# A hybrid attention and expert layer on one core: the first group's meta matmuls go ahead of the keys

## The chip, the core and the metric

The program runs on one core of a Trainium2 chip. The engines named here are PE (TensorE: matmuls, with weight loads on a row of their own, PEld), DVE (VectorE), ACT (ScalarE), POOL (GpSimd) and SP (SyncE, which here only issues DMAs). Each engine takes its instructions in the order of its own program and waits on semaphores. The metric is the device time of one launch in microseconds (us); of several runs the median is given.

## The reference, cut to what matters

There are 512 tokens with 1024 features. Sixteen learned meta tokens are put in front of them as extra keys and values, and their own outputs are dropped.

```python
h = concat([meta, x]); hn = rms_norm(h, attn_norm)
dq, dk, dv, sq, sk, sv = split(hn @ w_in)          # 1024 x 3072
a_out = rms_norm(diff_attention(dq, dk, dv), diff_norm)    # 4 heads, softmax minus lam * softmax
s_out = rms_norm(stick_breaking(sq, sk, sv), sb_norm)      # 8 heads, a cumulative product over keys
h = h + concat([a_out, s_out]) @ w_out
h = h + hier_moe(rms_norm(h, ffn_norm))            # 16 experts, 2 per token
return rms_norm(h, final_norm)[16:]
```

## The kernel before

The program has three parts: the input projection interleaved with attention (to about 300 us of the trace), routing (to about 340 us), and the sixteen experts with the final sum. The change lies in the first part, below 72 us.

**The projection's outputs.** The heads are cut into four groups; 0 and 1 hold stick-breaking heads, 2 and 3 the others. A group's projection is a list of outputs, made by `projection_outputs` (kept as `OUTS`) and numbered `o`: two of values (`v`), four of keys (`k`), two of queries (`q`) and one, `vm`, for the values of the sixteen meta tokens. Each output is summed in one of two PSUM banks, `PJ[:, o % 2]`. A bank is free for output `o` when output `o - 2` has been copied out of it ("emptied"): `v` and `vm` by ACT, `k` and `q` by DVE. PE counts finished outputs in the semaphore `proj_ps`, the copies are counted in `proj_act` and `proj_dve`.

**A weight piece.** A group reads three pieces of `w_in`, 1 MB each: its values (also read by `vm`), its keys and its queries. SP loads them into a ring of six slots. ACT rounds a piece to `w_hi` and DVE takes the remainder `w_lo`; a product is three matmuls (lines 1732 to 1734), a pair of halves at a time. `vm` reads the raw piece instead of the halves, so the slot of a values piece may be loaded again only when `w_lo` is there and `vm` is done (`wait_slot`, line 621).

**The meta values.** `vm` is eight matmuls (line 1786) that write four strips of 32 PSUM partitions, four partial sums. ACT copies the bank to `meta_strips` (line 994). `move_meta` issues three small DMAs on ACT's queue (line 1000) that bring strips 1 to 3 to partitions 0 to 15. `add_meta` on DVE waits for them, scales and adds the four in four small operations (lines 1353 and 1356) into `v_meta`, and counts `meta_ok`.

**The order of the work.** `timeline` writes out a list of events, and every engine walks through the same list, doing its own part of each event: `("step", o, s)` is a slice of a projection output, `("score", u)` the scores of a unit `u` (a head and a block of 128 queries), `("turn", u)` the transposes of its weights, `("mix", u)` the products with the values. Units of stick-breaking heads come in pairs: the scores of both are done with the even one, and the mix of both with the odd one. The steps of the next group's projection are laid between the units of the present group. Group 0's steps have no attention beside them; the first score follows the last of them. In `OUTS`, `vm` stands behind the values in groups 1 to 3, and behind the queries in group 0.

**What waits for what at the first unit.** `score` on PE waits, for the first unit of a group, for the last queries and the last keys to be emptied. `mix` waits for the turned weights, and for the first pair of a group also for the meta sum:

```python
pe.wait_ge(turned_ok, 2 * (u + 1))
if u in (UNITS_OF_GROUP[g], UNITS_OF_GROUP[g] + 1):
    pe.wait_ge(meta_ok, g + 1)
```

ACT's part of a score is two sigmoids (lines 1081 and 1082), DVE's a scan (line 1378), POOL's a product (line 826).

**The start.** Ahead of the keys of group 0 PE multiplies a small table for the attention bias (lines 1838 and 1839) and then spreads the tokens' inverse norms over all partitions (`replicate_rstd`, lines 1830 and 1833), for which it waits until ACT has them all (`rstd_ok`).

Of the kernel before, what the change touches and what calls it, by code (L numbers as in the profile page):

```python
# [80 lines left out]
def projection_outputs():  # L81

    outs = []
    for g in range(4):
        meta = [(g, "vm", 0)]
        outs += [(g, "v", 0), (g, "v", 1)] + meta * (g > 0)

        outs += [(g, "k", i) for i in range(4)]
        outs += [(g, "q", 0), (g, "q", 1)] + meta * (g == 0)
    return outs  # L90


OUTS = projection_outputs()
ON_ACT = {"v", "vm"}
STEPS_OF = {"q": 8, "k": 4, "v": 8, "vm": 2}
PIECE_OF = {"v": 0, "vm": 0, "k": 1, "q": 2}
# [120 lines left out]
def hybrid_layer(nc, x, meta_tokens, rel_table, attn_norm, w_in, lambda_q1, lambda_k1, lambda_q2, lambda_k2,  # L217
# [17 lines left out]
    with ExitStack() as ctx:  # L235
# [332 lines left out]
        def wait_used(eng, n):  # L568

            if n < IN_PIECES:  # L570
                outs_of = [o for o, (g, kind, _) in enumerate(OUTS) if kind != "vm" and 3 * g + PIECE_OF[kind] == n]
                eng.wait_ge(proj_ps, outs_of[-1] + 1)
            elif n < HEAD_PIECES:
                eng.wait_ge(wout_ps, TT * (n - IN_PIECES + 1))
            else:
                eng.wait_ge(piece_used, 2 * (n - HEAD_PIECES + 1))
# [344 lines left out]
        def _(act):  # L921
# [107 lines left out]
            for ev in EVENTS:  # L1029
                if ev[0] == "step":  # L1030
# [9 lines left out]
                        split_hi(BEGINS[o] + 1, (s // 3,))  # L1040
                    if s == STEPS_OF[kind] - 1:
                        empty(o)
                        if g > 0 and (kind, i) == ("k", 0):
                            move_meta(g)
                elif ev[0] in ("split_sb", "mturn"):
                    mixed_copy(ev[1])
# [16 lines left out]
                elif ev[0] == "score":  # L1063
# [14 lines left out]
                    if sbk:  # L1078
                        act.wait_ge(score_ps, n + 1)
                        z = score_tile(n, t)  # L1080
                        act.activation(work_a[:, u % 2, off:KEYS], z, ACT.Sigmoid, scale=-1.0).then_inc(score_act, 1)  # L1081
                        act.activation(work_b[:, u % 2, off:KEYS], z, ACT.Sigmoid).then_inc(score_act, 1)
                        if u == 0:
                            move_meta(0)
                    else:
                        for m, buf in enumerate((work_a, work_b)):

                            act.wait_ge(score_dve, 2 * (u - UNITS_OF_GROUP[2]) + m + 1)
                            act.activation(buf[:, u % 2, off:KEYS], buf[:, u % 2, off:KEYS], ACT.Exp,
                                           bias=row_ext[:, u % 2, m:m + 1], scale=-1.0,  # L1090
                                           accum_out=row_sum[:, u % 2, m:m + 1]).then_inc(exp_ok, 1)
# [182 lines left out]
        def _(dve):  # L1274
# [151 lines left out]
            for ev in EVENTS:  # L1426
                if ev[0] == "step":
# [2 lines left out]
                        split_lo(BEGINS[o] + 1, (s // 3,))  # L1430
                    if s == STEPS_OF[OUTS[o][1]] - 1:
                        empty(o)
                        if OUTS[o][0] > 0 and OUTS[o][1:] == ("k", 3):
                            add_meta(OUTS[o][0])
                elif ev[0] in ("split_sb", "mturn"):
                    mixed_rest(ev[1])
# [17 lines left out]
                                      ALU.mult).then_inc(head_ok, 1)  # L1454
                elif ev[0] == "score":
                    score(ev[1])
                    if ev[1] == 1:
                        add_meta(0)
                    if ev[1] == 4:
                        dve.wait_ge(ld_logit, 16 * 3)  # L1460
                        dve.tensor_tensor(w_logit[:, :, :], w_logit[:, :, :], ffn_col[:, :].unsqueeze(2).to_broadcast(
# [265 lines left out]
        def _(pe):  # L1727
# [24 lines left out]
            def wait_emptied(o):  # L1752
                pe.wait_ge(proj_act if OUTS[o][1] in ON_ACT else proj_dve, emptied_count(o))
# [99 lines left out]
            def score(u):  # L1853
# [5 lines left out]
                if u == UNITS_OF_GROUP[g]:  # L1859
                    wait_emptied(OUTS.index((g, "q", 1)))  # L1860
                    wait_emptied(OUTS.index((g, "k", 3)))

                maps = [(0, (head % 4) // 2), (HD, (head % 4) // 2)] if sbk else [(0, head % 2), (HD, head % 2)]
                if u == 0:
# [38 lines left out]
            def mix(u):  # L1903
                sbk, head, t = UNITS[u]
                g = group_of(UNITS[u])
                pe.wait_ge(turned_ok, 2 * (u + 1))
                if u in (UNITS_OF_GROUP[g], UNITS_OF_GROUP[g] + 1):
                    pe.wait_ge(meta_ok, g + 1)
                if u >= 2:
                    pe.wait_ge(mix_ok, mixes_before(u))  # L1910
                for b in range(t + 2):
# [300 lines left out]
```

## Time and profile before

| what | us |
|---|---|
| median of three runs (lowest, highest) | 638.86 (638.42, 639.66) |
| the profiled execution, its own time | 637.67 |
| its span, first to last instruction | 636.1 |
| PE busy in the span | 610.6 (96%) |
| mean granted TensorE clock | 0.987 of full |

The profiled execution is one of the fast ones of its kind and has about 1.6 us outside its span. In the profile a time is counted from the start of the span. A row of the engine timeline gives start, duration, engine, line of the kernel, operation, output and inputs, and in brackets how long the engine had stood idle and what ended that. Ends of matmuls are modelled and overlap, so the distance between starts is the better measure of PE.

### The profile page before, as it was taken

The numbers are of one execution on the slowest core, as the hardware profiler recorded it, in microseconds if no ns is written. First come the engines' busy times: TensorE is split into PE (matmuls) and PEld (weight loads), VectorE is DVE, ScalarE is ACT, GpSimd is POOL, SyncE is SP. The second block draws the span as 40 slices with busy tenths as digits, with TensorE's granted clock in tenths as the row PEclk, the third lists the DMA queues.
The fourth block names the chain that finished last, engine by engine and source line by source line (L and its number), as shares of the span: only waits on it lengthen the run. The fifth ranks groups of instructions, "written<-read, shape, count | busy, mean of one in ns | idle before, by whom it ended". The sixth has DMA issues, their size and how long they took to land.

```text
span 636.1 us, 10697 instructions
## 1 busy us (share of the span) xinstructions
PE 610.6 (96%) x3620; PEld 500.6 (79%) x3620; DVE 457.5 (72%) x647; ACT 420.2 (66%) x752; POOL 103.6 (16%) x157
## 2 busy tenths in 40 slices
PE   8899899999999999999899999999999999999994
PEld 7798697878778877788797888888888888888751
DVE  5442456335544557656878999999999999999957
ACT  6823345554576565556437888888888888888735
POOL 5310323221200000000152110011111111000044
PEclk9999899999999999999999999999999999999998
DMA  8924591023004232019579999999999999999247
GB/s 303 250 87 144 190 330 40 1 91 112 2 2 148 72 116 68 1 67 395 202 219 265 397 400 398 397 399 400 400 400 399 396 395 398 400 400 405 100 156 273
DMA packets 67957, 152.95 MB, mean 240 GB/s; under 512 B 3828, under 2 KB 16348, under 8 KB 67920
## 3 DMA queue, kind: packets, MB, share of 16 engines
q1 hardware_dynamic: 58544, 121.71, 53.0%
q0 software_dynamic: 8976, 30.54, 13.1%
q8 instruction: 23, 0.38, 0.2%
q10 hardware_dynamic: 400, 0.20, 0.1%
q14 instruction: 14, 0.11, 0.1%
HBM read 135.96 MB, written 17.62 MB: 241 GB/s over the span
## 4 chain that ended last, share of the span: by engine, by line
PE 87%; DVE 6%; ACT 3%; DMA 2%; issue 2%; SPq 0%; POOL 0%; DVEq 0%; ACTq 0%
PE S L1732 13%; PE S L1734 13%; PE S L1733 13%; PE PJ L1732 9%; PE PJ L1734 8%; PE PJ L1733 8%; PE S L1875 3%; PE PJ L2046 2%; PE S L2177 2%; PE PO L1917 2%; PE TX L1897 2%; PE PO L1921 2%; PE S L1797 1%; DMA h<-in_x_dram 1%; DMA rows<-rows 1%
## 5 line engine op out<-in xcount | busy, mean ns | idle before, releaser
L1732 PE MATMUL S<-w_hi,act_hi 128*128 128x512 f32 x384 | 152.6, 397 | 2.5 <-DVE act_lo L1616 1.1
L1734 PE MATMUL S<-w_hi,act_lo 128*128 128x512 f32 x384 | 150.0, 391 | 0.0
L1733 PE MATMUL S<-w_lo,act_hi 128*128 128x512 f32 x384 | 149.6, 390 | 0.0
L1638 DVE TENSOR_TENSOR w_lo<-raw,w_hi 128x1024 fp32r<-128x1024 f32 x90 | 108.8, 1224 | 7.3 <-ACT w_hi L1201 3.0
L1201 ACT ACTIVATE w_hi<-raw 128x1024 fp32r<-128x1024 f32 x90 | 95.4, 1060 | 19.1 <-PE S L1734 19.1
L1732 PEld LDWEIGHTS S<-w_hi,act_hi 128*128 128x128 f32 x384 | 72.2, 188 | 17.2 <-issue 2.0
L1734 PEld LDWEIGHTS S<-w_hi,act_lo 128*128 128x128 f32 x384 | 72.1, 188 | 15.3
L1733 PEld LDWEIGHTS S<-w_lo,act_hi 128*128 128x128 f32 x384 | 72.3, 188 | 13.9
L1287 DVE TENSOR_TENSOR w_lo<-raw,w_hi 128x1024 fp32r<-128x1024 f32 x40 | 52.5, 1331 | 24.2 <-ACT w_hi L946 23.9
L1732 PE MATMUL PJ<-w_hi,act_hi 128*128 128x256 f32 (+1 forms) x192 | 66.6, 347 | 0.3
L1732 PE MATMUL PJ<-act_hi,w_hi 128*128 128x264 f32 (+1 forms) x192 | 66.6, 347 | 0.0
L1733 PE MATMUL PJ<-act_lo,w_hi 128*128 128x264 f32 (+1 forms) x192 | 62.0, 323 | 0.0
L1734 PE MATMUL PJ<-act_hi,w_lo 128*128 128x264 f32 (+1 forms) x192 | 62.0, 323 | 0.0
L1378 DVE TENSOR_TENSOR_SCAN attn_buf<-attn_buf 128x144 f32<-128x144 f32 (+3 forms) x32 | 27.3, 855 | 47.7 <-ACT attn_buf L1081 47.7
L1733 PE MATMUL PJ<-w_lo,act_hi 128*128 128x256 f32 (+1 forms) x192 | 61.6, 321 | 0.0
L1734 PE MATMUL PJ<-w_hi,act_lo 128*128 128x256 f32 (+1 forms) x192 | 61.5, 320 | 0.0
L1201 ACT ACTIVATE w_hi<-attn_buf 128x1024 fp32r<-128x1024 f32 x44 | 46.7, 1062 | 11.1 <-PE S L1734 11.1
L1638 DVE TENSOR_TENSOR w_lo<-attn_buf,w_hi 128x1024 fp32r<-128x1024 f32 x44 | 51.2, 1220 | 0.0
L946 ACT ACTIVATE w_hi<-raw 128x1024 fp32r<-128x1024 f32 x40 | 41.4, 1064 | 14.0 <-PE PJ L1734 9.9
L850 POOL DMA_DIRECT2D slot_rows<-rows x15 | 8.8, 587 | 241.0 <-DVE rows L1623 241.0
L826 POOL TENSOR_TENSOR attn_buf<-attn_buf 128x144 f32<-128x144 f32 (+3 forms) x32 | 27.1, 847 | 108.6 <-DVE attn_buf L1378 108.6
L1732 PEld LDWEIGHTS PJ<-w_hi,act_hi 128*128 128x128 f32 x192 | 36.6, 190 | 8.2 <-issue 4.5
(276 smaller groups left out, 1085.7 us busy)
## 6 DMA issues: line engine op xcount, KB each, us to landing
raw<-in_w_down_dram SPq DMA_DIRECT2D x31, 1024.0 KB, 14.4
attn_buf<-in_w_gate_dram SPq DMA_DIRECT2D x16, 1024.0 KB, 14.7
raw<-in_w_in_dram SPq DMA_DIRECT2D x11, 1024.0 KB, 11.3
raw<-in_w_gate_dram SPq DMA_DIRECT2D x9, 1024.0 KB, 13.1
raw<-in_w_up_dram SPq DMA_DIRECT2D x9, 1024.0 KB, 12.9
attn_buf<-in_w_up_dram SPq DMA_DIRECT2D x8, 1024.0 KB, 14.4
v_buf<-in_w_up_dram SPq DMA_DIRECT2D x8, 1024.0 KB, 13.9
slot_rows<-rows POOLq DMA_DIRECT2D x15, 512.0 KB, 7.1
```

Source lines behind the costliest of these rows:

```text
L826: pool.tensor_tensor(work_a[:, u % 2, off:KEYS], work_b[:, u % 2, off:KEYS], stick[:, u % 2, off + 1:KEYS + 1], ALU.mult).then_inc(weight_ ...
L946: act.activation(w_hi[:, 2 * (n % 2) + half, :], raw_half(n, half), ACT.Copy).then_inc(piece_hi, 1)
L1201: act.activation(w_hi[:, 2 * (n % 2) + half, :], raw_half(m, half), ACT.Copy).then_inc(piece_hi, 1)
L1287: dve.tensor_tensor(w_lo[:, b, :], raw_half(n, half), w_hi[:, b, :].bitcast(F32), ALU.subtract).then_inc(piece_lo, 1)
L1378: dve.tensor_tensor_scan(stick[:, u % 2, off:KEYS][:, ::-1], keep, keep, 1.0, ALU.mult, ALU.bypass).then_inc(stick_ok, 1)
L1638: dve.tensor_tensor(w_lo[:, b, :], raw_half(m, half), w_hi[:, b, :].bitcast(F32), ALU.subtract).then_inc(piece_lo, 1)
L1732: pe.matmul(dst, lh, rh, start=start, stop=False)
L1733: pe.matmul(dst, lh, rl, start=False, stop=False)
L1734: return pe.matmul(dst, ll, rh, start=False, stop=stop)
L1875: last = pe.matmul(score_tile(n + m, t)[:, c], q_t[r:r + HD, g % 2, b, P * t:P * t + P], k_t[r:r + HD, g % 2, b, c], start=True, stop=not ...
L1897: pe.transpose(TX[:, P * b:P * b + P], w[:, META + P * b:META + P * b + P], ident[:, :])
L1917: last = pe.matmul(PO[HD * i:HD * i + HD, 0:P], values[:, c:c + HD], turned[:, i, at], start=(b == 0), stop=(b == t + 1))
```

## The change: what it does

In `OUTS` of group 0, `vm` moves from behind the queries to behind the values, as in the other groups. `move_meta(0)` on ACT moves from behind the first sigmoids to behind the first keys; `add_meta(0)` on DVE from behind the second unit's scan to behind the last keys. PE's wait for `meta_ok` moves, in all four groups, from the first mixes to the first scores. With `vm` as output 2 the numbers of the outputs behind it in group 0 rise by one, and with them the bank that each uses; two special cases for `vm` fall away.

```diff
     for g in range(4):
-        meta = [(g, "vm", 0)]
-        outs += [(g, "v", 0), (g, "v", 1)] + meta * (g > 0)
+        outs += [(g, "v", 0), (g, "v", 1), (g, "vm", 0)]
 
         outs += [(g, "k", i) for i in range(4)]
-        outs += [(g, "q", 0), (g, "q", 1)] + meta * (g == 0)
+        outs += [(g, "q", 0), (g, "q", 1)]
...
-                outs_of = [o for o, (g, kind, _) in enumerate(OUTS) if kind != "vm" and 3 * g + PIECE_OF[kind] == n]
+                outs_of = [o for o, (g, kind, _) in enumerate(OUTS) if 3 * g + PIECE_OF[kind] == n]
...
-                        if g > 0 and (kind, i) == ("k", 0):
+                        if (kind, i) == ("k", 0):
                             move_meta(g)
...
-                        if u == 0:
-                            move_meta(0)
...
-                        if OUTS[o][0] > 0 and OUTS[o][1:] == ("k", 3):
+                        if OUTS[o][1:] == ("k", 3):
                             add_meta(OUTS[o][0])
...
-                    if ev[1] == 1:
-                        add_meta(0)
...
                 if u == UNITS_OF_GROUP[g]:
                     wait_emptied(OUTS.index((g, "q", 1)))
                     wait_emptied(OUTS.index((g, "k", 3)))
+                    pe.wait_ge(meta_ok, g + 1)
...
-                if u in (UNITS_OF_GROUP[g], UNITS_OF_GROUP[g] + 1):
-                    pe.wait_ge(meta_ok, g + 1)
```

On PE, behind the values of group 0 and the bias table, the rows before are these (`ident,rstd` is the spreading of the inverse norms, `act_hi,w_hi 128x264` the first of the keys):

```order
L1838 MATMUL TX<-attn_buf,rel_sb 4x512 [waits ld_onehot]
L1839 MATMUL PO<-attn_buf,rel_sb 4x143
L1830 MATMUL S<-ident,rstd 128x16 [waits turn_lo,rstd_ok]
L1833 MATMUL S<-ident,rstd 128x128 x4
L1732 MATMUL PJ<-act_hi,w_hi 128x264 [waits piece_lo,piece_hi,proj_act]
```

and these with the change, where lines have moved up by five (`raw,at_slot` are the eight meta matmuls):

```order
L1833 MATMUL TX<-attn_buf,rel_sb 4x512 [waits ld_onehot]
L1834 MATMUL PO<-attn_buf,rel_sb 4x143
L1781 MATMUL PJ<-raw,at_slot 32x256 [waits meta_x_ok,proj_act,turn_lo]
L1781 MATMUL PJ<-raw,at_slot 32x256 x7
L1825 MATMUL S<-ident,rstd 128x16 [waits turn_lo,rstd_ok]
L1828 MATMUL S<-ident,rstd 128x128 x4
L1727 MATMUL PJ<-act_hi,w_hi 128x264 [waits piece_lo,piece_hi,proj_act]
```

The meta matmuls now stand ahead of the wait for the inverse norms. At the other end of group 0's projection PE has before, between the last of the queries and the first scores (`S<-pool_buf`):

```order
L1734 MATMUL PJ<-act_hi,w_lo 128x512
L1786 MATMUL PJ<-raw,at_slot 32x256 [waits meta_x_ok,proj_dve]
L1786 MATMUL PJ<-raw,at_slot 32x256 x7
L1875 MATMUL S<-pool_buf 128x144 [waits consts,proj_dve]
L1875 MATMUL S<-pool_buf 128x144
```

and with the change:

```order
L1729 MATMUL PJ<-act_hi,w_lo 128x512
L1871 MATMUL S<-pool_buf 128x144 [waits meta_ok,consts,proj_dve]
L1871 MATMUL S<-pool_buf 128x144
```

Nothing stands between the queries and the scores any more, and the scores wait for the meta sum too. On DVE, from the last two keys on, the rows before are (`w_lo` the split of a piece, `pool_buf<-PJ,gain` keys and queries emptied, `rows<-rows,rstd` and `v_meta` the meta sum, `attn_buf<-attn_buf` the scans):

```order
L1340 TENSOR_TENSOR pool_buf<-PJ,gain 128x264 [waits proj_ps] x3
L1287 TENSOR_TENSOR w_lo<-raw,w_hi 128x1024 [waits piece_hi] x2
L1333 SCALAR_TENSOR_TENSOR pool_buf<-PJ,gain 128x512 [waits proj_ps] x2
L1375 SCALAR_TENSOR_TENSOR lam_s<-lam_s 128x1 [waits lam_exp,consts,score_act]
L1378 SCALAR_TENSOR_TENSOR attn_buf<-attn_buf 128x144
L1287 TENSOR_TENSOR w_lo<-raw,w_hi 128x1024 [waits piece_hi]
L1378 SCALAR_TENSOR_TENSOR attn_buf<-attn_buf 128x144 [waits score_act]
L1353 TENSOR_SCALAR rows<-rows,rstd 16x256 [waits rstd_ok,consts,meta_moved]
L1356 SCALAR_TENSOR_TENSOR rows<-rows,rstd 16x256 [waits dve_chain] x2
L1356 SCALAR_TENSOR_TENSOR v_meta<-rows,rstd 16x256 [waits dve_chain]
L1287 TENSOR_TENSOR w_lo<-raw,w_hi 128x1024 [waits piece_hi]
L1378 SCALAR_TENSOR_TENSOR attn_buf<-attn_buf 128x272 [waits weight_pool,score_act] x2
```

and with the change:

```order
L1337 TENSOR_TENSOR pool_buf<-PJ,gain 128x264 [waits proj_ps] x3
L1350 TENSOR_SCALAR rows<-rows,rstd 16x256 [waits rstd_ok,consts,meta_moved]
L1353 SCALAR_TENSOR_TENSOR rows<-rows,rstd 16x256 [waits dve_chain] x2
L1353 SCALAR_TENSOR_TENSOR v_meta<-rows,rstd 16x256 [waits dve_chain]
L1284 TENSOR_TENSOR w_lo<-raw,w_hi 128x1024 [waits piece_hi] x2
L1330 SCALAR_TENSOR_TENSOR pool_buf<-PJ,gain 128x512 [waits proj_ps] x2
L1372 SCALAR_TENSOR_TENSOR lam_s<-lam_s 128x1 [waits lam_exp,consts,score_act]
L1375 SCALAR_TENSOR_TENSOR attn_buf<-attn_buf 128x144
L1284 TENSOR_TENSOR w_lo<-raw,w_hi 128x1024 [waits piece_hi]
L1375 SCALAR_TENSOR_TENSOR attn_buf<-attn_buf 128x144 [waits score_act]
L1284 TENSOR_TENSOR w_lo<-raw,w_hi 128x1024 [waits piece_hi]
L1375 SCALAR_TENSOR_TENSOR attn_buf<-attn_buf 128x272 [waits weight_pool,score_act] x2
```

The meta sum has left the scans of the first pairs and stands ahead of the split of the next piece and of the queries.

## Rows read from the trace of the kernel before

**Rows 1.** The page's strip of the span in 40 slices: TensorE's granted clock, tenths.

```profile
PEclk9999899999999999999999999999999999999998
```

**Rows 2.** PE's timeline, 54 to 72 us: meta matmuls, scores, mix, transposes, next scores.

```profile
54.39 1.07 PE L1786 MATMUL PJ<-raw,at_slot 128*32 128x256 f32 x16
55.39 0.52 PE L1875 MATMUL S<-pool_buf 64*128 64x144 f32 x4
...
66.23 0.44 PE L1917 MATMUL PO<-attn_buf,v_buf 128*64 128x128 f32 x4 [2.04 <-DVE v_meta L1356]
...
68.98 0.69 PE L1897 MATMUL TX<-ident,attn_buf 128*128 128x128 f32 x2 [0.30 <-POOL attn_buf L826]
...
71.32 0.94 PE L1875 MATMUL S<-pool_buf 64*128 64x400 f32 x4
```

**Rows 3.** The chain that ended last, 58 to 68 us (start, us, what).

```profile
58.37 5.82 DMA rows<-rows
...
64.22 0.35 DVE rows L1353
...
66.01 1.21 DVE w_lo L1287
```

**Rows 4.** Stretches: time, busy us of PE, PEld, DVE, ACT, POOL, granted clock, DMA.

```profile
26.10:28.60 2.50, 0.00 (x1) 0.00 (x0) 0.89 (x2) 2.34 (x9) 0.56 (x1) 1.00 1.09 331
28.60:32.40 3.80, 3.76 (x18) 3.77 (x19) 0.00 (x0) 2.20 (x4) 0.57 (x1) 0.55 0.34 108
...
64.00:70.00 6.00, 3.66 (x21) 2.79 (x20) 4.14 (x7) 1.30 (x6) 2.05 (x3) 0.72 0.63 219
...
316.00:320.00 4.00, 4.00 (x25) 4.00 (x25) 3.73 (x13) 1.49 (x2) 1.14 (x1) 0.61 0.14 30
...
336.00:340.00 4.00, 2.84 (x14) 1.91 (x12) 1.71 (x2) 2.95 (x4) 2.36 (x3) 1.00 1.02 171
```

**Rows 5.** PE's timeline around the inverse norms: bias table, inverse norms, first of the keys.

```profile
25.70 0.40 PE L1839 MATMUL PO<-attn_buf,rel_sb 32*4 32x143 f32 x2
28.64 0.36 PE L1830 MATMUL S<-ident,rstd 16*128 16x16 f32 x2 [2.54 <-issue]
...
30.63 0.57 PE L1732 MATMUL PJ<-act_hi,w_hi 128*128 128x264 f32 x1
```

**Rows 6.** DVE's timeline: meta input, last keys, a piece's split, last queries.

```profile
25.29 0.42 DVE L1308 TENSOR_TENSOR at_slot<-act_hi,act_lo 128x256 f32<-128x256 f32 x1
...
43.38 0.43 DVE L1340 TENSOR_TENSOR pool_buf<-PJ,gain 128x264 f32<-128x264 f32 x1 [2.51 <-PE PJ L1734]
44.53 2.36 DVE L1287 TENSOR_TENSOR w_lo<-raw,w_hi 128x1024 fp32r<-128x1024 f32 x2 [0.72 <-ACT w_hi L946]
...
54.50 0.69 DVE L1333 SCALAR_TENSOR_TENSOR pool_buf<-PJ,gain 128x512 f32<-128x512 f32 x1 [4.87 <-PE PJ L1734]
```

**Rows 7.** ACT's timeline: second values emptied, split of group 1's values, strips' DMAs.

```profile
28.57 0.84 ACT L989 ACTIVATE v_buf<-PJ,rstd 128x256 f32<-128x256 f32 x2
...
43.44 2.01 ACT L946 ACTIVATE w_hi<-raw 128x1024 fp32r<-128x1024 f32 x2 [9.92 <-PE PJ L1734]
...
56.25 2.10 ACTq L1000 DMA_DIRECT2D rows<-rows  x2
```

**Rows 8.** PE's timeline in group 1: the same mix, and the scores behind it.

```profile
127.41 0.44 PE L1917 MATMUL PO<-attn_buf,v_buf 128*64 128x128 f32 x4
...
130.65 0.61 PE L1875 MATMUL S<-pool_buf 64*128 64x400 f32 x2
```

**Rows 9.** SP's timeline, 20 to 72 us: the loads behind the meta matmuls.

```profile
55.58 3.26 SPq L604 DMA_DIRECT2D raw<-in_w_in_dram  x3
```

**Rows 10.** The strips' DMAs in group 0 (tile `rows`), issue to landing.

```profile
DMA to landing us min/median/max: 5.8/6.3/6.7
```

**Rows 11.** PE's waits, 300 to 340 us: total, times, longest.

```profile
PE TX L2036 <- DVE at_slot L1543: 1.8, 2, 1.4
PE TX L2054 <- DVE pool_buf L1612: 0.9, 1, 0.9
```

## The prediction, made before the changed kernel was run

> **What bounds the kernel now.** I read the page first: PE is busy 610.6 of 636.1 us, so what counts is what stands on PE's own path. The strip of its granted clock shows full speed nearly everywhere; between its first slices and the routing the dips are small, and two lie in the part that the change touches [rows 1]. Then I read PE's timeline there. At the first mix PE stands idle for 2.04 us, and what ended the wait is `v_meta` [rows 2]. The chain of waits says why: the strips' third DMA leaves at 58.37 and takes 5.82 us, the four small additions on DVE start at 64.22, and the split that stands behind them on DVE starts at 66.01, so the additions take 1.8 us [rows 3]. The idle time is not the whole price. From 64 to 70 the mean granted clock is 0.72 [rows 4]: after the idle time the matmuls ran at 1.2 instead of 2.4 GHz. There is a second such place: PE idles for 2.54 us up to 28.64, where it waits for the inverse norms [rows 5], and in the 3.8 us behind it the clock is 0.55 on average [rows 4].
>
> **The change part by part.**
>
> *The wait at the first mix goes.* The meta sum is now ready long before. The meta matmuls need their input, which DVE has at 25.29 + 0.42 = 25.71 [rows 6], and PE reaches them at 25.70 + 0.40 = 26.1 [rows 5]. They last about 1.0 us, the distance from 54.39 to the scores at 55.39 [rows 2], so they end near 27.1. ACT copies their bank behind the second values (28.57 + 0.84 = 29.4 [rows 7]), before about 30. `move_meta` then stands behind the split of the queries' piece, after which ACT idles 9.92 us up to 43.44, so from 33.5 [rows 7]. Issuing the first two DMAs takes 2.1 us [rows 7]; the third starts near 35.6, and with the longest landing of the three before, 6.7 us [rows 10], all strips are there by 42.3. DVE reaches the additions at 43.38 + 0.43 = 43.81 [rows 6]. So they don't wait, and end at 45.6.
>
> What this gives is read from the same piece of work later on. From the first mix to the next row of scores the program needs 71.32 - 66.23 = 5.09 us [rows 2], with the slow clock and a wait of 0.30 for POOL in it. In group 1 the same mix and the same 18 projection matmuls and three transposes need 130.65 - 127.41 = 3.24 us [rows 8]. That is 1.85 us more than needed, and with the idle time 2.04 + 1.85 = **3.89 us**. The wait for POOL goes too: its scan stood on DVE behind the split that started at 66.01 [rows 3], held up by the additions. Bounds: 2.04 if the slow stretch stays for another reason, 3.89 otherwise; I take 3.89, as nothing else in these rows idles PE there.
>
> *The meta matmuls leave the end of the projection.* That is 1.0 us of PE, but it lay beside other work: DVE empties the last queries from 54.50 to 55.19 [rows 6], and the scores wait for that as well. They started at 55.39 [rows 2]; now they can start between 55.2 and 55.4. Gain 0 to 0.2, I take **0.1**. Uncovered, PE now idles for about 0.8 us there.
>
> *Their new place costs nothing on PE.* They fill 1.0 us of the 2.54 us in which PE waits for ACT's last inverse norm [rows 5]; ACT's work up to that point doesn't change. 1.54 us of idle time are left. The first keys now wait for the second values to be emptied instead of the first, at 29.4 [rows 7]; they started at 30.63 [rows 5], and even at full clock, with the 1.99 us from 28.64 to 30.63 halved, they would start at 29.6. The copy of the strips on ACT lies ahead of a wait for PE and is hidden, too.
>
> *Whether the clock still falls at 28.6* is the term I can't read. At most it gives back the slow stretch: 0.55 over 3.8 us means that 3.4 us ran at half clock [rows 4], which is 1.7 us. At least it gives nothing. The clock fell after idle times of 2.54 and 2.04 us; behind the two waits of together 1.8 us, the longer 1.4, just ahead of 316 us, it was 0.61 [rows 4, 11]. It did not fall from 336 to 340, with PE idle for 4.00 - 2.84 = 1.16 us and a longest wait of 0.9 [rows 4, 11]. The single wait of 1.54 is nearest to the one of 1.4, so I take **0** and keep 1.7 as the other end.
>
> *DVE, ACT and SP.* On DVE the additions now stand ahead of a split of 2.36 us and the two emptyings of 0.69 us [rows 6]; 45.6 + 2.36 + 0.69 ends at 48.7 at the earliest, well ahead of the last queries at 54.50. The strips have 5.8 us of slack in this: landed as late as 49.6, with 1.8 + 2.36 + 0.69 + 0.69 behind them, they would still not move the scores. On ACT three DMA issues leave the place between the first sigmoids and the next split, where they held up ACT; that work is now earlier, and nothing is added to PE's path. On SP the slot of the first piece is free as soon as the meta matmuls end: the loads that started at 55.58 [rows 9] start, two of them, near 27 us, and the third when its slot is split. They then run beside the strips' DMAs, as they did before, so I keep 6.7 us for those.
>
> *The wait for `meta_ok` at the scores* is free in all groups: DVE does the additions ahead of emptying the last queries, for which the scores wait already.
>
> *Sum.* 637.67 - 3.89 - 0.1 = 633.7 us against the profiled execution; the runs' median lies 1.19 us above that execution, so I forecast 638.86 - 4.0 = **634.9 us**. Behind this stretch PE is nearly always busy, and later loads and splits hang on PE's own progress, so I expect the whole of it to arrive at the end.
>
> **The rivals.**
>
> 1. *The clock no longer falls at 28.6.* The meta matmuls then keep PE busy enough. 634.9 - 1.7 = 633.2 us. For it speaks the quiet stretch with 1.16 us of idle time, against it the wait of 1.4 us [rows 4, 11].
>
> 2. *The clock falls ahead of the first scores instead.* The 1.0 us of matmuls taken away there leaves PE idle for 0.8 us, and a slow stretch like the others costs 1.7 us: 636.6 us. Against it: the wait of 0.9 us in 336 to 340 us left the clock at 1.00 [rows 4, 11]. The Trainium skill speaks for this rival ("TensorE: Matmul & The Clock Gate", section "What's actually happening"): the default state is the throttled one, and activity releases it, so matmuls that fill a gap have a worth of their own. By that rule the sum would come out at this rival's 636.6 us, by the row at 634.9.
>
> 3. *Given back at the next transposes.* If the third unit's weights are no earlier than before, PE waits for POOL up to 68.98 instead of 0.30 us, and only what is left of the slow clock behind that is won, some 0.6 us: about 638.3 us, no measurable change. For it: PE did wait there [rows 2]. Against: what held that scan was the split behind the additions [rows 3].
>
> 4. *Slower: the strips land late.* DVE stands at the additions in its order, and behind them the split, both queries and so the first scores. With 5.54 us of work between landing and scores, a landing at 49.6 costs nothing, one at 53.7 eats the whole gain, one at 56 gives about 641 us. The price comes from the three 1 MB loads that now start earlier. Against it: that is 18 to 20 us behind the last issue, and 6.7 was the longest beside the same loads [rows 9, 10].
>
> **How the numbers follow.** My forecast has 0.50, the first rival 0.29, the second 0.11, the third 0.07, the fourth 0.03. The forecast and the first rival hold 0.79; the range takes in the second as well, from 632.6 to 636.6 us. A difference under 0.2%, 1.3 us, can't be told from no change. Faster by more are the forecast and the first two rivals, 0.90; within it the third, 0.07; slower the fourth, 0.03.
>
> **What the profile after would show.** Right: the sixteen meta passes start near 26.1; PE idles for some 1.5 us up to 28.6 and 0.8 us ahead of the first scores; the first mix has no wait for `v_meta`, and no clock below 1.00 from 60 to 70 us; the additions start when the last keys are emptied, near 43.8; the distance from that mix to the next scores is about 3.3 us. Wrong: a new wait of PE between 55 and 70 us, above all at the transposes; additions that wait for the strips; a clock that falls at another place. The granted clock from 28.6 to 32.4 decides between the forecast and the first rival.

## The result and the profile after

| | before | changed |
|---|---|---|
| median of four runs each, us (lowest, highest) | 638.66 (638.42, 639.66) | 632.66 (631.59, 633.45) |
| ratio (of the runs, not the quotient of the two medians), 95% interval | | 0.9901 [0.9881, 0.9922] |
| profiled execution, its own time | 637.67 | 631.92 |
| span | 636.1 | 630.3 |
| mean granted clock | 0.987 | 0.993 |

The change gains 6.0 us where 4.0 were forecast. The median lies at the very end of the range that was given, 632.6 to 636.6 us; taken as 0.9901 of the 638.86 us from which the forecast starts, it is 632.5, just outside. The page's clock strip, which answers to [rows 1], has lost the dip in its fifth place; that of the last place stays. The dip in the twentieth place is that of the routing, which the kernel before had at 316 to 320 us [rows 4], spread over two slices:

```profile
PEclk9999999999999999999899999999999999999998
```

PE's timeline answers to [rows 2] and [rows 5]. The meta matmuls now stand at 26.61, ahead of the inverse norms. The scores (54.12), the mix (62.65), the transposes (64.06) and the next scores (65.91) follow one another; of these rows only two have idle time before them, 1.35 and 0.78 us, and none waits for `v_meta` or for POOL.

```profile
26.61 1.07 PE L1781 MATMUL PJ<-raw,at_slot 128*32 128x256 f32 x16
29.04 0.39 PE L1825 MATMUL S<-ident,rstd 16*128 16x16 f32 x2 [1.35 <-ACT rstd L932]
...
30.27 0.37 PE L1727 MATMUL PJ<-act_hi,w_hi 128*128 128x264 f32 x1
...
54.12 0.52 PE L1871 MATMUL S<-pool_buf 64*128 64x144 f32 x4 [0.78 <-DVE pool_buf L1330]
...
62.65 0.44 PE L1911 MATMUL PO<-attn_buf,v_buf 128*64 128x128 f32 x4
...
64.06 0.38 PE L1893 MATMUL TX<-ident,attn_buf 128*128 128x128 f32 x2
...
65.91 0.94 PE L1871 MATMUL S<-pool_buf 64*128 64x400 f32 x4
```

The same stretches as in [rows 4] (time, busy us of PE, PEld, DVE, ACT, POOL, granted clock, DMA share, GB/s): the clock is 1.00 in all three, also from 28.6 to 32.4, where it was 0.55. There the DMAs now move 346 GB/s, where they moved 108: the loads have come forward.

```profile
26.10:28.60 2.50, 1.58 (x19) 0.50 (x17) 1.30 (x8) 2.40 (x7) 0.56 (x1) 1.00 1.09 335
28.60:32.40 3.80, 3.36 (x27) 3.34 (x28) 0.26 (x1) 3.31 (x8) 0.00 (x0) 1.00 1.06 346
...
64.00:70.00 6.00, 6.00 (x53) 5.12 (x53) 1.99 (x3) 2.18 (x7) 2.47 (x4) 1.00 0.34 135
```

DVE's timeline, against [rows 6]: the four additions run from 42.60, right behind the last keys and without waiting for a strip.

```profile
42.25 0.43 DVE L1337 TENSOR_TENSOR pool_buf<-PJ,gain 128x264 f32<-128x264 f32 x1 [2.51 <-PE PJ L1729]
42.60 0.33 DVE L1350 TENSOR_SCALAR rows<-rows,rstd 16x256 f32<-16x256 f32 x1
...
43.98 0.47 DVE L1353 SCALAR_TENSOR_TENSOR v_meta<-rows,rstd 16x256 f32<-16x256 f32 x1
...
53.37 0.69 DVE L1330 SCALAR_TENSOR_TENSOR pool_buf<-PJ,gain 128x512 f32<-128x512 f32 x1 [4.87 <-PE PJ L1729]
```

The strips, against [rows 10]:

```profile
DMA to landing us min/median/max: 5.3/5.4/6.0
```

From starts in PE's timelines the time can be shared out by stage. Each column is the distance between two starts, in us: "norms" is the spreading of the inverse norms, "keys" the first matmul of the keys, "s1", "s2", "s3" the first, second and third rows of scores, "mix" the first mix.

| profiled execution | span start to norms | norms to keys | keys to s1 | s1 to s2 | s2 to mix | mix to s3 | behind s3 | span |
|---|---|---|---|---|---|---|---|---|
| before | 28.64 | 1.99 | 24.76 | 5.27 | 5.57 | 5.09 | 564.8 | 636.1 |
| changed | 29.04 | 1.23 | 23.85 | 5.27 | 3.26 | 3.26 | 564.4 | 630.3 |
| difference | +0.40 | -0.76 | -0.91 | 0.00 | -2.31 | -1.83 | -0.4 | -5.8 |

So 4.14 us come from the wait at the first mix and the slow stretch behind it, and 1.67 us from the stretch between the inverse norms and the first scores. Of the 0.91 between keys and first scores most is the clock too: the first matmuls of the keys followed one another at about 0.22 us before and at 0.12 now.

One more number is used below. Where PE has work, half of the time at the lower clock is lost against full speed, so (1 - mean clock) x span is called the **time lost to the clock**, and a run's time less that is the **rest** (work and waits). It is taken from every timed run and averaged. It also counts the end of the span, where the clock is low but PE has no work left, so that nothing is really lost there. In the profile of the kernel before:

```profile
630.00:636.00 6.00, 0.00 (x0) 0.00 (x0) 2.79 (x5) 1.65 (x4) 0.00 (x0) 0.50 0.64 251
```

That is some 3.2 of its 8.3 us, and 2.4 of 4.1 us in the profile of the changed kernel. In the first set of comparisons, 23 runs of the kernel before lost 8.3 us with a rest of 630.2; over three sets the changed kernel lost 4.6 to 5.7 us, rest 627.2 to 627.4. Some 3 us of the gain are rest and some 3 us clock.

### The profile page after: what moved, and what is told of

Its sections match the earlier page's. It is cut to its first block, busy times and chain, and to the rows that moved or that the text cites. A ratio compares the mean times of both kernels' runs of the same rounds, so it can differ in the third digit from the quotient of the medians.

```text
span 630.3 us, 10697 instructions
## 1 busy us (share of the span) xinstructions
PE 606.5 (96%) x3620; PEld 497.2 (79%) x3620; DVE 456.9 (72%) x647; ACT 420.2 (67%) x752; POOL 103.9 (16%) x157
## 4 chain that ended last, share of the span: by engine, by line
PE 86%; ACT 6%; DVE 5%; issue 1%; DMA 0%; DVEq 0%; ACTq 0%
PE S L1727 13%; PE S L1729 13%; PE S L1728 13%; PE PJ L1727 9%; PE PJ L1729 8%; PE PJ L1728 8%; PE S L1871 4%; PE PJ L2040 2%; PE S L2171 2%; PE PO L1911 2%; PE TX L1893 2%; PE PO L1915 2%; ACT act_hi L965 2%; PE S L1792 2%; ACT w_hi L945 1%
```

## The experiments

Two questions were open: how much of the gain is the granted clock and how much is work and waits; and why the strips were late in the kernel before. `keep_busy(dst, n)` is the kernel's own function for n transposes of a constant into unused PSUM; where it is added, the layer's numbers don't change.

**Where the clock is held up by hand in the kernel before**

E1 fills a part of PE's idle time ahead of the inverse norms: 1.2 us of it are left.

```diff
             def replicate_rstd():
+                keep_busy(S[:, 0, 0:P], 9)
                 pe.wait_ge(rstd_ok, 5)
```

> The kernel before, with nine transposes of the identity (some 1.0 us, the length of the meta matmuls) ahead of the wait for the inverse norms; the result is computed as before. Clock theory (of the 6.0 us that the change gave, 1.7 come from the granted clock no longer falling at 28.6 us): the clock stays at 1.00 from 28.6 to 32.4 us, and the time is 1.7 us under the kernel before, near 637.0; the wait at the first mix and the slow stretch behind it stay. Work theory (the 2 us beyond the forecast come from the meta matmuls' own 1.0 us off PE's path and from ACT and DVE being relieved): no gain, 638.7, whatever the clock does.

Measured: 637.66 against 638.45 us, ratio 0.9989 [0.9977, 1.0002]; time lost 7.3 us. The first view has E1's stretches, the second its PE timeline:

```profile
28.60:32.40 3.80, 3.37 (x27) 3.35 (x28) 0.27 (x1) 3.04 (x7) 0.57 (x1) 1.00 0.35 110
...
66.00:72.00 6.00, 4.80 (x26) 3.72 (x24) 1.06 (x2) 0.90 (x4) 2.73 (x4) 0.72 0.50 199
```

```profile
64.82 0.44 PE L1918 MATMUL PO<-attn_buf,v_buf 128*64 128x128 f32 x4 [1.94 <-DVE v_meta L1356]
...
67.58 0.54 PE L1898 MATMUL TX<-ident,attn_buf 128*128 128x128 f32 x2 [1.20 <-POOL attn_buf L826]
```

In this execution the clock is 1.00 at 28.6, behind the fill. It is the quickest of E1's twelve (636.11 us, mean clock 0.995); seven of the twelve have a mean clock of 0.987, the most common one in the kernel before, and what the clock did at 28.6 in those is not seen. The wait at the mix is still there, and the transposes now wait 1.20 us for POOL instead of 0.30, and the clock is 0.72 behind that. The interval includes no change, so the worth of the clock at 28.6 can't be read from this run.

E2 holds the clock up through the wait at the first mix.

```diff
+                if u == 1:
+                    keep_busy(PO[:, P:2 * P], 16)
                 if u in (UNITS_OF_GROUP[g], UNITS_OF_GROUP[g] + 1):
                     pe.wait_ge(meta_ok, g + 1)
```

> The kernel before, with sixteen transposes of the identity (some 1.8 us) inside PE's wait for the meta sum at the first mix; the wait itself stays. Clock theory: the idle time of 2.04 us stays as time, but the clock no longer falls behind it, so some 1.5 us are won (1.85 less the 0.3 that PE waits for POOL at the next transposes, which stays), near 637.1. Work theory: what the change gave there is the wait alone and the relieved queues, and this kernel has both as before: 638.7.

Measured: 637.41 us, 0.9990 [0.9976, 1.0004]. E2's stretch, then its waits of PE from 50 to 80 us (total, times, longest):

```profile
64.00:70.00 6.00, 4.73 (x43) 4.11 (x41) 4.14 (x7) 2.12 (x7) 0.76 (x1) 1.00 0.89 296
```

```profile
PE TX L1897 <- POOL attn_buf L826: 1.3, 1, 1.3
PE PO L1919 <- DVE v_meta L1356: 0.3, 1, 0.3
```

The clock is 1.00 where it was 0.72, and no gain can be told: PE reaches the transposes sooner and waits 1.3 us for POOL there. Over the runs the time lost falls to 6.4 us, but the rest rises to 631.4. So the slow stretch behind the mix was in good part hidden by a scan that was late as well. Its price comes back only where the transposes don't wait for POOL instead.

E6 is E1 with 20 transposes, which leave 0.4 us idle.

```diff
+                keep_busy(S[:, 0, 0:P], 20)
                 pe.wait_ge(rstd_ok, 5)
```

> The kernel before, with twenty transposes (some 2.3 us) in place of nine ahead of the wait for the inverse norms, so that hardly any idle time is left there. Clock theory: nine left 1.2 us of idle time, and the clock fell in part of the runs; with none left it falls in no run, and a whole slow stretch of 1.7 us is won: 636.8, mean clock near 0.990. Rival: transposes don't hold the clock and what the nine gave (0.8) is chance: no more than 0.8, or nothing.

Measured: 636.04 against 638.49 us, 0.9958 [0.9943, 0.9973]; time lost 4.4 us, rest 631.5. E6's stretches and its waits:

```profile
28.60:32.40 3.80, 3.50 (x29) 3.48 (x30) 0.40 (x1) 3.04 (x7) 0.37 (x1) 1.00 0.33 108
...
64.00:70.00 6.00, 4.57 (x36) 3.50 (x37) 2.47 (x4) 1.39 (x5) 2.73 (x4) 1.00 0.72 271
```

```profile
PE PO L1918 <- DVE v_meta L1356: 1.5, 1, 1.5
PE TX L1898 <- POOL attn_buf L826: 1.2, 1, 1.2
```

In this profile the clock stayed at 1.00 behind the mix too, although PE had waited 1.5 us there. It is the quickest of E6's eight runs (633.91 us, mean clock 0.997; six of them have 0.990 to 0.994), so it is not the typical one. The median's gain is 2.4 us: in this set the kernel before lost 8.6 us to the clock with a rest of 630.2, so the clock gives some 4 us and the waits take 1.4 of that back. The clock alone thus doesn't make the 6.0 us.

**Which part of the change gives the gain**

E3 puts the meta matmuls between the keys and the queries and makes the sum behind the queries, with the wait still at the mix. Nothing is done to the gap ahead of the inverse norms.

```diff
-        outs += [(g, "k", i) for i in range(4)]
-        outs += [(g, "q", 0), (g, "q", 1)] + meta * (g == 0)
+        outs += [(g, "k", i) for i in range(4)] + meta * (g == 0)
+        outs += [(g, "q", 0), (g, "q", 1)]
...
-                        if g > 0 and (kind, i) == ("k", 0):
+                        if (kind, i) == ("k" if g > 0 else "vm", 0):
                             move_meta(g)
...
-                        if OUTS[o][0] > 0 and OUTS[o][1:] == ("k", 3):
+                        if OUTS[o][1:] == (("k", 3) if OUTS[o][0] > 0 else ("q", 1)):
                             add_meta(OUTS[o][0])
...
-                        if u == 0:
-                            move_meta(0)
...
-                    if ev[1] == 1:
-                        add_meta(0)
```

> The meta matmuls stand between the keys and the queries of the first group, their strips' transfers right behind their copy, the additions behind the last queries, the wait for the sum at the first mix as before. So the wait at the mix is gone, but the gap at 28.6 us is as empty as before. Clock theory: the wait and the slow stretch at the mix go (3.9 us), the slow stretch at 28.6 stays, the meta matmuls' 1.0 us is on PE's path and the emptying of the last queries is uncovered (0.8 us lost): 638.7 - 3.9 + 0.8 = 635.6. Work theory: all is won but the meta matmuls' 1.0 us on PE's path: 633.7.

Measured: 634.42 us, 0.9931 [0.9912, 0.9950]. E3's stretches:

```profile
28.60:32.40 3.80, 3.25 (x14) 3.24 (x15) 0.00 (x0) 1.89 (x6) 0.31 (x1) 0.50 0.37 121
...
62.00:70.00 8.00, 8.00 (x68) 7.02 (x68) 3.57 (x5) 4.31 (x14) 4.25 (x6) 1.00 0.32 131
```

The mix doesn't wait (s2 to mix 3.26, mix to s3 3.26 us), and at 28.6 the clock is 0.50. The profile is E3's slowest run. The median lies between the two numbers expected, 4.0 us below the kernel before and 1.0 to 2.6 above the three medians of the changed one (632.66, 631.79, 633.40): the wait is the larger part, but the new place gives something of its own.

E9 moves the meta matmuls alone: `move_meta(0)`, `add_meta(0)` and PE's wait stay where they were in the kernel before.

```diff
-        meta = [(g, "vm", 0)]
-        outs += [(g, "v", 0), (g, "v", 1)] + meta * (g > 0)
+        outs += [(g, "v", 0), (g, "v", 1), (g, "vm", 0)]
...
-        outs += [(g, "q", 0), (g, "q", 1)] + meta * (g == 0)
+        outs += [(g, "q", 0), (g, "q", 1)]
...
-                outs_of = [o for o, (g, kind, _) in enumerate(OUTS) if kind != "vm" and 3 * g + PIECE_OF[kind] == n]
+                outs_of = [o for o, (g, kind, _) in enumerate(OUTS) if 3 * g + PIECE_OF[kind] == n]
```

> One part of the change alone: the meta matmuls go ahead of the keys, but the strips' transfers, the additions on DVE and the wait at the first mix stay where they were before. Clock theory: the gap at 28.6 us is filled as in the changed kernel and the matmuls are off the end of the projection, so the stretch from the wait for the inverse norms to the first scores is as short as there (25.1 instead of 26.8 us); the wait at the mix stays at some 2 us, and the transposes behind it wait for POOL for some 1.2 us when the clock doesn't fall there. 638.5 - 1.7 = 636.8. Work theory: the meta matmuls' 1.0 us, hidden beside the emptying of the last queries, were worth next to nothing, so 638.4; what the change gave beyond the forecast came from the earlier transfers and additions.

Measured: 632.90 against 638.65 us, 0.9916 [0.9895, 0.9937]. In the same set the changed kernel had 633.40, so no difference can be told. The strips, issued at 55.0 to 56.9 us, and PE's timeline:

```profile
DMA to landing us min/median/max: 1.8/2.5/2.5
```

```profile
62.68 0.44 PE L1916 MATMUL PO<-attn_buf,v_buf 128*64 128x128 f32 x4
...
65.22 0.44 PE L1896 MATMUL TX<-ident,attn_buf 128*128 128x128 f32 x2 [0.98 <-POOL attn_buf L825]
```

The time is well below both numbers expected, and this is the run that corrects the explanation. The strips leave only 1.3 us earlier than before [rows 3, 7], and the mix doesn't wait: they land in 2.5 us and not in 6.3. Leaving the transfers and the additions at their old place costs a wait of 0.98 us for POOL (mix to s3 4.44 instead of 3.26). What made the strips late is seen in the DMA throughput from 50 to 75 us, 40 slices of 0.625 us, first of the kernel before, then of E9:

```profile
GB/s 0 0 0 0 0 0 0 0 0 0 38 177 352 372 385 377 356 356 344 351 328 311 342 346 352 375 411 341 44 20 0 0 400 406 275 413 184 0 26 0
```

```profile
GB/s 0 0 0 0 0 0 0 0 26 0 26 0 26 26 0 0 0 0 0 393 406 39 0 0 0 0 406 419 262 413 177 26 0 0 0 308 419 112 0 0
```

Before, the end of the meta matmuls frees a slot of the ring, and three 1 MB loads [rows 9] run from about 57 to 67 us; the strips leave as they begin. In E9 no such load runs from 50 to 62 us, and the strips have the DMA engines to themselves.

E13 is E9 with the loads held back to about where they were in the kernel before: SP issues them from 53.5 us here and from 55.6 us there [rows 9].

```diff
             for n in range(1, IN_PIECES):
                 wait_slot(n)
+                if n == RING:
+                    sp.wait_ge(proj_ps, OUTS.index((0, "q", 1)) + 1)
                 load_in(n)
```

> The kernel with the meta matmuls alone moved, and SP held ahead of the seventh piece's load until the last queries of the first group are done, so that the three 1 MB loads start beside the strips' transfers again, near 53.5 us. Load theory (the wait at the first mix before the change was made by these loads, which the end of the meta matmuls lets go at the very time at which the strips are sent): the strips land in some 6 us instead of 2.5, the wait for the meta sum at the first mix is back, 1.5 to 2 us, and the time is some 2 to 3.5 us over the kernel with the matmuls alone (632.9): 635 to 636.5. Rival (the strips land sooner for another reason, such as ACT's queue): landing and time stay, 632.9.

Measured: 637.22 against 638.98 us, 0.9972 [0.9955, 0.9989]; time lost 6.9 us, rest 630.1. E13's strips, its waits of PE, and its stretch:

```profile
DMA to landing us min/median/max: 5.7/5.9/6.3
```

```profile
PE PO L1918 <- DVE v_meta L1357: 1.8, 1, 1.8
PE TX L1898 <- POOL attn_buf L827: 1.1, 1, 1.1
```

```profile
64.00:70.00 6.00, 4.26 (x27) 3.78 (x28) 2.84 (x4) 1.39 (x5) 2.72 (x4) 0.66 0.51 200
```

With the meta matmuls at the new place and only the loads late, the wait of 1.8 us and the slow stretch are back, and the rest is that of the kernel before (629.9 us in this set). The median lies 0.7 us above the range expected. The 1.8 us that are still gained are clock: the kernel before lost 8.9 us in this set.

E14 is the opposite, the kernel before, in which SP starts those loads only when the strips are there.

```diff
                 wait_slot(n)
+                if n == RING:
+                    sp.wait_ge(meta_moved, 16 * (STRIPS - 1))
                 load_in(n)
```

> The kernel before, all in its old order, with SP held ahead of the seventh piece's load until the strips have landed. Load theory: the strips land in some 2.5 us instead of 6, and the wait of 2.0 us at the first mix and the slow stretch behind it are gone by this alone; the transposes' wait for POOL (1.0 us) stays; 638.6 - 2.0 - 0.8 = 635.8 or less. Rival: no gain, 638.6, or a loss if the loads are late for their splits.

Measured: 633.99 us, 0.9921 [0.9896, 0.9946]. E14's strips and its waits of PE:

```profile
DMA to landing us min/median/max: 1.9/2.4/2.5
```

```profile
PE TX L1899 <- POOL attn_buf L828: 0.4, 1, 0.4
...
PE S L1832 <- issue: 2.4, 1, 2.4
```

One wait on SP in the kernel before gives 5.0 us, with no matmul moved; the rest falls to 627.9 us. The mix no longer waits; between the profiles, 3.5 us are gained from the second scores to the third, and the gap of 2.4 us ahead of the inverse norms is as it was. So the meeting of strips and loads is shown from both sides. By the Trainium skill ("DMA: Bandwidth & Descriptors", section "Queues, rings and completion order") each DMA engine takes turns between the queue rows that have work for it, a packet at a time. The trace agrees: 5.7 to 6.7 us beside the loads in the kernel before and E13, about 2.5 alone in E9 and E14, and the strips are through before the loads are. These runs don't tell such turns from another kind of sharing.

E8 leaves everything of the change in place, but PE waits for `meta_ok` at the first mixes again.

```diff
                 if u == UNITS_OF_GROUP[g]:
-                    pe.wait_ge(meta_ok, g + 1)
...
+                if u in (UNITS_OF_GROUP[g], UNITS_OF_GROUP[g] + 1):
+                    pe.wait_ge(meta_ok, g + 1)
```

> The changed kernel with one part undone: PE waits for the meta sum at the first mixes, as before the change, not at the first scores. Both theories: no difference, 632.6, since DVE has the sum ahead of the last queries, for which the scores wait anyway. If the place of the wait cost or gave something, it would show as a difference beyond the scatter of the changed kernel, about 1 us.

Measured: 632.36 us, 0.9897 [0.9878, 0.9916]; its five stages from the norms to the third scores are those of the changed kernel within 0.01 us. Where the wait stands is worth nothing.

**Whether the clock stays up in the changed kernel**

E5 and E10 are the changed kernel once more, in two further sets.

> The changed kernel once more, beside others on one chip, for more runs of it. Clock theory in the form that the first four runs left: the granted clock behind the wait for the inverse norms still falls in some runs and not in others. So the runs lie on levels near 631.7 and 633.4 us, with mean clocks near 0.993 and 0.990, and what is left of each run when the time lost at half clock is taken off is one level, near 627.4. Work theory: the scatter of the times has nothing to do with the clock.

> The changed kernel, for comparison on one chip with the next two. Both theories: 631.8 to 632.7.

Measured: E5 631.79 us, 0.9887 [0.9868, 0.9906]; E10 633.40 us, 0.9911 [0.9890, 0.9933]. E5's profile reads as the first, with the clock up and an idle time of 1.67 us ahead of the inverse norms. E10's profile, first PE's timeline and then its stretches:

```profile
28.72 0.61 PE L1825 MATMUL S<-ident,rstd 16*128 16x16 f32 x2 [1.34 <-ACT rstd L932]
```

```profile
28.60:32.40 3.80, 3.68 (x16) 3.64 (x17) 0.00 (x0) 2.21 (x6) 0.00 (x0) 0.50 1.09 348
32.40:36.20 3.80, 3.80 (x23) 3.80 (x22) 2.41 (x3) 1.47 (x2) 2.68 (x5) 0.61 1.11 361
```

The idle time is 1.34 us, as in the first profile, and the clock fell: from the inverse norms to the first scores it took 28.07 us instead of 25.08. That is 3.0 us, about twice the price of the slow stretch in [rows 4]. Behind the third scores E10's execution is 0.9 us quicker than the first: in the routing its clock stayed at 1.00 from 308 to 320 us, where the first had 0.64 from 312 to 316. The fourteen runs of the changed kernel lie in two clumps: seven from 631.56 to 631.92 us and one at 632.17, and six from 633.27 to 633.66. The mean clock is 0.992 to 0.993 in the lower and 0.990 to 0.991 in the upper. The three profiles fit: two in the lower clump with the clock up at 28.6, one in the upper with the clock down. What the clock did there in the other eleven runs is not seen. So it is likely, but not shown, that the clumps are made at 28.6, and their distance of 1.7 us is not simply the price of one fall there. E8's five runs, with the same stages, include two between the clumps (632.36 and 632.51 us).

E4 and E11 are one edit in two sets: the changed kernel with transposes in what is left of the gap.

```diff
             def replicate_rstd():
+                keep_busy(S[:, 0, 0:P], 11)
                 pe.wait_ge(rstd_ok, 5)
```

> The changed kernel, with eleven transposes of the identity (some 1.3 us) behind the meta matmuls, in what is left of PE's wait for the inverse norms. Clock theory: the slower of the changed kernel's runs (633.4, mean clock 0.990) had one more slow stretch than the faster (631.6, 0.993); if that one lies at 28.6 us, all runs are now near 631.7 with a clock of 0.993. Work theory, or if the stretch lies elsewhere: the same two levels as the changed kernel, median 632.7.

> The changed kernel with eleven transposes in the rest of the first gap, again, beside it. Clock theory: 0.5 to 1.5 us faster than the changed kernel, with a mean clock higher by 0.001 to 0.003. Rival (the difference of the first run was between chips or chance): the same time and clock.

Measured: E4 631.21 us, 0.9889 [0.9867, 0.9912]; E11 631.33 us, 0.9890 [0.9869, 0.9910], beside E10's 633.40 in its set, so 2.1 us quicker where 0.5 to 1.5 were expected. E11's stretches:

```profile
26.10:28.60 2.50, 2.50 (x28) 1.57 (x27) 1.52 (x9) 2.44 (x6) 0.56 (x1) 1.00 1.08 281
28.60:32.40 3.80, 3.48 (x29) 3.22 (x28) 0.00 (x0) 3.28 (x10) 0.00 (x0) 1.00 1.07 346
```

All ten runs lie between 630.79 and 632.22 us: the upper clump is gone. The time lost is 3.6 us, against some 5.2 for the changed kernel. This is the quickest version of the study, although its interval against the kernel before overlaps that of the changed kernel.

E7 and E12 go on from E4. E7 fills the 0.78 us ahead of the first scores and a gap in the routing as well; E12 fills only that in the routing.

```diff
+                if u == 0:
+                    keep_busy(S[:, 0, 0:P], 6)
                 if u == UNITS_OF_GROUP[g]:
...
+            keep_busy(S[:, 1, 0:P], 12)
             for c in range(2):
                 pe.wait_ge(at_slot_ok, c + 3)
```

> The changed kernel with all three gaps of PE filled by transposes that compute nothing new: eleven in the rest of the wait for the inverse norms, six ahead of the first scores, twelve in the routing ahead of the wait for the slot marks (the longest wait there, 1.4 us, behind which the clock fell in most profiles). Clock theory: one slow stretch (1.7 us) less than with the first gap alone, 629.5, with a mean clock of 0.997 and no work won. Rival: the clock at those places isn't set by the idle time, or the transposes stand in the way of the work behind them: 631.2 or more.

> As the last, with twelve more transposes in the routing ahead of the wait for the slot marks, and the gap ahead of the first scores left idle. Clock theory: the routing takes 30.1 instead of 31.0 us in every run, so up to 1 us is won over the last in the runs in which its clock fell there, none in the others: 630.3 to 631.2. Rival: the transposes stand in the way of later work, as the kernel with three gaps filled (632.0) may suggest: 631.5 or more.

Measured: E7 631.98 us, 0.9889 [0.9870, 0.9908]; E12 631.65 us, 0.9894 [0.9873, 0.9915]. The time lost falls to 2.8 and 2.4 us, yet the times are no better than E4's and E11's: the rest rises by 1.3 and 1.4 us. In the profiles of E7 and E12 what follows the routing (from the transposes of its output, near 333 us, to the end) takes 297.5 us, against 296.7 in the changed kernel's. Why that is was not settled.

## Why the prediction was right or wrong

**The wait at the first mix goes**: right that it goes, and 0.25 us too small. It measured 4.14 us (2.31 + 1.83) where 3.89 were taken. The distance from mix to scores came out at 3.26 us, against 3.24 in [rows 8]. The additions ran at 42.60 instead of 43.81, with the strips issued from 30.73, not from 33.5, and landed before 39. What the step didn't see is why the strips were late. It took the early start as the cure; E9 shows that a sum left at its old place does nearly as well once the loads are elsewhere, and E13 and E14 that the loads were the cause. The early sum gives the last 1.0 to 1.2 us, at the transposes.

**"Whether the clock still falls at 28.6"**: this is the step that failed. It was taken as 0, by the nearest wait in [rows 11], with 1.7 us kept as the other end, which is the first rival. The profile after had the clock at 1.00 behind 1.35 us of idle time, and that gave 0.76 + some 0.75 us. E10 had the clock down behind 1.34. So neither end is the answer: at this length the clock falls in some executions and not in others, and of the fourteen runs eight lie in the lower clump and six in the upper, 1.7 us apart. A term between the ends was called for, by an estimate half of the 1.7, about 0.85. The size of the other end was off as well: where the clock did fall, in E10, it cost 3.0 us there. The row from the routing that served as a stand-in has the same property. Behind the same two waits there (1.8 us, the longest 1.4) the clock fell in seven profiles (the kernel before, the changed kernel, E2, E3, E5, E8, E14) and stayed at 1.00 in seven (E1, E4, E6, E9, E10, E11, E13).

**The meta matmuls leave the end of the projection**: 0.1 was taken and about 0.15 is left of the 0.91 when the clock's part is set aside. PE idles 0.78 us there, as said.

**Their new place costs nothing on PE**: right. They start at 26.61 instead of 26.1, and the idle time left is 1.35 instead of 1.54, because in this execution the bias table began 0.58 us later and the inverse norms were ready only 0.40 us later. E5's left 1.67.

**DVE, ACT and SP**: "I keep 6.7" held as a bound: 5.3 to 6.0 us beside the loads (4.5 to 5.9 in E10), with over 3 us of slack. The wait at the scores cost nothing; E8 shows it alone.

**The sum.** Between the two profiled executions the stages account for the whole 5.8 us: 4.14 at the mix, some 0.15 at the end of the projection and some 1.5 of clock, which counts in full as it stayed up in this one. (Ahead of the norms and behind the third scores the two differ by +0.4 and -0.4 us, which cancel.) What is missing from 4.0 to 6.0 us in the medians is 0.25 at the mix, a clock term of some 0.85, and about 0.9 that no stage accounts for; where that comes from stays open. The 23 runs of the kernel before in the first set differ among themselves by up to 4.7 us, and medians of a few runs carry some of that. Even the upper clump, 633.5 us, in which by E10's profile the clock is down as the forecast had it, lies 1.4 us below the forecast.

**The rivals.** The first came true in about half of the runs, if the clumps are what the three profiles make them. The second fell: PE idled 0.78 us ahead of the first scores in all three profiles of the changed kernel and the clock stayed up, as the row of 0.9 us had it. The Trainium skill's rule behind that rival ("TensorE: Matmul & The Clock Gate", section "What's actually happening"), that the throttled state is the default and activity releases it, fits the gap ahead of the inverse norms instead: behind a filled gap the clock was 1.00 there in the profiles of E1, E4, E6 and E11. E1's and E6's profiles are the quickest runs of their kernels; E4 and E11 rest on ten runs, of which none lies in the upper clump. The third fell in the changed kernel, where the transposes don't wait, but its mechanism is real: it took back part of the gains of E1 and E2 and costs E9 0.98 us. The fourth fell: the strips had landed before DVE came to them.

## What to carry to other kernels

When a small transfer is late, look at what else the same event releases: here the end of eight matmuls set off both three strips of 16 KB and three loads of 1 MB, and moving either away gave most of the gain. Before a slow stretch is priced at its full length, see whether another engine's result is due inside it, since a faster PE only waits there. Where an idle time lies at a length at which the clock sometimes fell, price it at a part of the slow stretch, and fill it if it is cheap to fill.

## What the runs showed of the hardware

- Three 16 KB transfers from SBUF to SBUF took 1.8 to 2.5 us to land with the DMA engines free (E9, E14), and 4.5 to 6.7 us beside 1 MB loads on another queue (the kernel before, the changed kernel, E3, E10, E13).
- The granted clock went to the lower level (0.50 over 28.6 to 32.4 us, 1.2 GHz) behind 1.34 us of idle time in one execution and stayed at 2.4 GHz behind 1.35 and 1.67 us in two others of the same kernel. With eleven transposes against the identity in that gap it stayed at 2.4 GHz in both profiles (E4, E11).
- Most of the scatter between runs of the kernel before goes with the clock: over 23 runs the times have a standard deviation of 1.1 us, the times less the time lost to the clock 0.46. For the fourteen runs of the changed kernel it is 0.89 and 0.33. In E1, E6 and E9, where a faster PE waits for another engine, taking the clock off leaves the scatter as it was (about 1.0, 1.2 and 0.8 us).
